# Value projections of the samples' tile in unsplit f32 over four column strips, gate rows from two 64-row halves, other homes for three weight slabs

## What was changed

The samples' tile becomes the first unit of each value slab and is computed from plain f32: the own tokens' scaled operand `ho` (32 tokens of it) against the unsplit slab in `raw`, the eight k tiles dealt to four column strips of 32 PSUM partitions. ScalarE copies the four strips to SBUF, and after the next unit one f32 matmul with `sel` (a stacked identity) adds them into bank 7, from where ScalarE copies values and gates. A `raw` place is now held until that unit has read it. Rows of gates contract 64 partitions at a time, and `dg` holds two heads' diagonals at half size. Slabs 31, 32 and 34 have other homes, the cosine and sine tables load later, and the first two places of the own weights swap.

```diff
@@ -78,10 +78,10 @@
 
 
 UNITS = [("km", c, h) for c in range(NC) for h in range(H)]
-UNITS += [("vm", i, t) for i in range(2) for t in range(TILES + 1)]
+UNITS += [("vm", i, t) for i in range(2) for t in (TILES,) + tuple(range(TILES))]
 for g_ in range(G):
     UNITS += [("ka", g_, c, half) for c in range(2 if g_ == 0 else 1) for half in range(2)]
-    UNITS += [("va", g_, t) for t in range(KEY_TILES[g_] + 1)]
+    UNITS += [("va", g_, t) for t in (KEY_TILES[g_],) + tuple(range(KEY_TILES[g_]))]
 N_ALL = len(UNITS)
 UNITS += [("qa", g, half) for g in range(G) for half in range(2)]
@@ -278,7 +278,13 @@
         past = put("past", [P, SEQ])
         put = overlay(TEMP, TEMP_END)
         k2 = put("k2", [P, 2, KA_N])
-        own_w = [place(f"own_w{i}", [P, TILE16], F32, RING + 4 * TILE16 * i) for i in range(OWN_RING)]
+        SILU = starts["k2"] + 8 * KA_N
+        sel = place("sel", [P, P], F32, SILU)
+        strips = place("strips", [P, V_W[0]], F32, SILU + 4 * P)
+        ident64 = place("ident64", [P, HD], F32, SILU + 4 * P + 4 * V_W[0])
+        assert SILU + 4 * P + 4 * V_W[0] + 4 * HD <= TEMP_END
+
+        own_w = [place(f"own_w{i}", [P, TILE16], F32, RING + 4 * TILE16 * (i if i > 1 else 1 - i)) for i in range(OWN_RING)]
         put = overlay(RING + 4 * TILE16 * OWN_RING, TEMP)
         sg = put("sg", [P, KT, 2, OWN])
         put = overlay(HS, ACTS)
@@ -452,17 +462,21 @@
 
         def halves_at(s):
 
-            if s in (2, S_KM - 1):
+            if s in (2, S_KM - 2, S_KM + 1):
                 return whx[:], wlx[:]
             j = s % 2 if s < 2 or s >= S_KM else (s - 1) % 2
+            if s == S_KM - 1:
+                j = 0
             w = 8 * V_W[0] if s == S_VM else TILE16
             return whi[:, j, 0:w], wlo[:, j, 0:w]
 
         def place_before(s):
 
-            if s == S_KM - 1:
+            if s == S_KM - 2:
                 return 2
-            return s - 3 if s in (3, 4, S_KM, S_KM + 1) else s - 2
+            if s == S_KM + 3:
+                return S_KM - 1
+            return s - 3 if s in (3, 4, S_KM - 1, S_KM, S_KM + 1) else s - 2
 
         def landings(s):
 
@@ -486,6 +500,22 @@
 
         def y_half(i):
             return slice(KT // 2 * i, KT // 2 * (i + 1))
+
+        def of_samples(n):
+
+            u = UNITS[n]
+            return (u[0] == "vm" and u[2] == TILES) or (u[0] == "va" and u[2] == KEY_TILES[u[1]])
+
+        SAMPLE_UNITS = [n for n in range(N_ALL) if of_samples(n)]
+        SAMPLE_OF = {slab_of(n): n for n in SAMPLE_UNITS}
+
+        def width_of(n):
+            return V_W[UNITS[n][1]] if UNITS[n][0] == "vm" else H * HD
+
+        def gate_diagonal(h):
+
+            o = 4 * (h % 2)
+            return dg[:, o:o + 4, :].rearrange("p a b -> p (a b)").rearrange("p (t s) -> p t s", t=TILES)
 
         own_total = htmp[:, 0, 0:OWN]
 
@@ -516,10 +546,12 @@
             for s in range(2, SPLIT_SLABS):
 
                 sp_.wait_ge(slab_ready, s - 1)
+                if s - 2 in SAMPLE_OF:
+                    sp_.wait_ge(proj_full, SAMPLE_OF[s - 2] + 1)
                 slab(s)
                 if s == S_KM + 3:
 
-                    sp_.wait_ge(acc_full, N_ACC)
+                    sp_.wait_ge(*slab_used(S_KM + 1))
                     sp_.dma_start(cost[:], cos_t).then_inc(tab_in, 16)
                     sp_.dma_start(sint[:], sin_t).then_inc(tab_in, 16)
                     sp_.dma_start(own_cos, cos_t[:, 0:OWN]).then_inc(tab_in, 16)
@@ -539,6 +571,7 @@
             stack_keys(0, KA_AT[1])
             sp_.wait_ge(slab_ready, SPLIT_SLABS)
             own_slab(0)
+            sp_.wait_ge(proj_full, SAMPLE_OF[SPLIT_SLABS - 1] + 1)
             own_slab(1)
             sp_.wait_ge(*emptied(INDEX[("ka", G - 1, 0, 1)]))
@@ -553,6 +586,7 @@
                 for g in range(G):
                     sp_.dma_start(k_out[:, g], kaT[:, :, KA_AT[g]:KA_AT[g] + OWN]).then_inc(stored, 16)
                     sp_.dma_start(v_out[:, g], va[:, VA_AT[g]]).then_inc(stored, 16)
+                sp_.wait_ge(samples_out, len(SAMPLE_UNITS))
                 sp_.dma_start(vs_out, va[0:T, VA_SAMPLE:VA_SAMPLE + G]).then_inc(stored, 16)
                 sp_.wait_ge(m_ready, 1)
                 sp_.dma_start(m_out, mq[:]).then_inc(stored, 16)
@@ -699,6 +733,29 @@
                                    act_lo[:, k, chunk(c)], k == 0, k == 1)
                     mm.then_inc(acc_full, 1)
 
+            def sample_unit(n):
+
+                w = width_of(n)
+                pe.wait_ge(ho_ready, KT)
+                for k in range(KT):
+                    j = k % 4
+                    mm = pe.matmul(ps[32 * j:32 * j + 32, n % 4, 0:w], ho[:, k, 0:32], raw[:, slab_of(n) % 2, k * w:(k + 1) * w],
+                                   start=(k < 4), stop=(k >= 4))
+                mm.then_inc(proj_full, 1)
+
+            def add_strips(n):
+                i = SAMPLE_UNITS.index(n)
+                if i == 0:
+                    pe.wait_ge(sel_ready, 1)
+                    pe.wait_ge(std_ready, 6)
+                else:
+                    pe.wait_ge(samples_out, i)
+                if i == 3:
+                    pe.wait_ge(w8_ready, 1)
+                pe.wait_ge(strips_out, i + 1)
+                w = width_of(n)
+                pe.matmul(ps[:, 7, P:P + w], sel[:], strips[:, 0:w], start=True, stop=True).then_inc(strips_full, 1)
+
             def unit_over_all(n):
 
                 u = UNITS[n]
@@ -708,6 +765,9 @@
                     pe.wait_ge(slab_ready, s + 1)
                 if n >= 4:
                     pe.wait_ge(*emptied(n - 4))
+                if of_samples(n):
+                    sample_unit(n)
+                    return
                 for k in range(KT):
                     if u[0] == "km":
                         pe.wait_ge(h_ready, 24 + 8 * u[1] + k + 1)
@@ -723,8 +783,7 @@
                     else:
                         w = V_W[u[1]] if u[0] == "vm" else H * HD
                         t = u[2]
-                        last = TILES if u[0] == "vm" else KEY_TILES[u[1]]
-                        toks = slice(0, P) if t == last else tile_at(t)
+                        toks = tile_at(t)
                         cl = slice(k * w, (k + 1) * w)
                         out = bank(n % 4, w)
                         pe.matmul(out, h_hi[:, k, toks], w_hi[:, cl], start=(k == 0), stop=False)
@@ -735,9 +794,8 @@
             def token_factors():
 
                 pe.wait_ge(rstd_ready, 6)
-                for t in range(TILES + 1):
-                    toks = slice(0, P) if t == TILES else tile_at(t)
-                    mm = pe.transpose(ps[:, 4 + t // 4, P * (t % 4):P * (t % 4) + P], every_rstd[:, toks], ident)
+                for t in range(TILES):
+                    mm = pe.transpose(ps[:, 4 + t // 4, P * (t % 4):P * (t % 4) + P], every_rstd[:, tile_at(t)], ident)
                 mm.then_inc(rt_full, 1)
 
             def forget_sums(t):
@@ -761,11 +819,14 @@
                 if h > 0:
                     pe.wait_ge(rows_used, h)
                 for i in range(2):
-                    mm = pe.matmul(bank(5 + i, 512), ones, dg[:, 4 * i:4 * i + 4, :].rearrange("p t s -> p (t s)"), start=True, stop=True)
+                    r = slice(HD * i, HD * i + HD)
+                    mm = pe.matmul(bank(5 + i, 512), con[r, C_ONES:C_ONES + P], gate_diagonal(h)[r].rearrange("p t s -> p (t s)"),
+                                   start=True, stop=True)
                 mm.then_inc(row_full, 1)
 
             def sample_rows():
                 pe.wait_ge(dg8_ready, 1)
+                pe.wait_ge(samples_out, 3)
                 pe.matmul(ps[:, 7, 0:H * T], con[0:T, C_ONES:C_ONES + P], dg8[:].rearrange("p h s -> p (h s)"), start=True, stop=True).then_inc(row8_full, 1)
 
             def maximum_rows():
@@ -995,15 +1056,19 @@
                     token_factors()
             for n in range(n_vm, n_vm + 2 * (TILES + 1)):
                 unit_over_all(n)
+                if of_samples(n - 1):
+                    add_strips(n - 1)
                 t = n - n_vm - (TILES + 1)
-                if t >= 3:
-                    for i in range(2 * (t - 3), min(2 * (t - 2), TILES + 1)):
+                if t >= 4:
+                    for i in range(2 * (t - 4), min(2 * (t - 3), TILES + 1)):
                         forget_sums(i)
             n = n_vm + 2 * (TILES + 1)
-            sample_at = INDEX[("va", 0, 5)]
+            sample_at = INDEX[("va", 0, 4)]
             rows_after = {n + 1: 0, n + 3: 1, n + 5: 2, n + 7: 3}
             for n in range(n, N_ALL):
                 unit_over_all(n)
+                if of_samples(n - 1):
+                    add_strips(n - 1)
                 if n in rows_after:
                     gate_row(rows_after[n])
                 if n == sample_at:
@@ -1158,6 +1223,14 @@
                     act.wait_ge(sums_scaled, u[1] + 1)
                 else:
                     act.wait_ge(proj_full, n + 1)
+                if n < N_ALL and of_samples(n):
```

(60 more changed lines are left out.)

## The computation

```python
D_MODEL, SEQ, DEC_SEQ, M_HEADS, M_DK, A_HPG, A_HD = 1024, 1024, 8, 4, 128, 4, 64
x = x + 0.5 * swiglu(rmsnorm(x, g_ffn1), w1_gate, w1_up, w1_down)
h = rmsnorm(x, g_mix)
z = h @ w_in
qm, km, vm, ig, fg, og, qa, ka, va, gm, ga = jnp.split(z, offs, axis=-1)
vm = vm.reshape(B, S, M_HEADS, M_DV)
ig_log = ig.astype(F32) + b_igate.astype(F32)
lf = jax.nn.log_sigmoid(fg.astype(F32) + b_fgate.astype(F32))
# inside the mLSTM scan
b = jnp.cumsum(lf, axis=-1)
log_w = jnp.where(causal, b[..., :, None] - b[..., None, :] + ig[..., None, :], -jnp.inf)
m_t = jnp.maximum(log_inter, jnp.max(log_w, axis=-1))
# dilated attention, three groups of heads (window, dilation)
va = va.reshape(B, S, A_HEADS, A_HD)
...
x = x + merged @ w_out
x = x + 0.5 * swiglu(rmsnorm(x, g_ffn2), w2_gate, w2_up, w2_down)
```

## Baseline

| | |
|---|---|
| time, median of 3 runs | 1227.71 us (1226.92 to 1272.97) |
| the profiled execution | 1225.36 us, span 1223.2 us |
| spans of the 8 cores | 1218.4 to 1223.2 us |
| granted TensorE clock | 0.996 to 0.997 on every core |
| TensorE matmuls busy | 1204.2 us, 98% of the span |
| VectorE busy | 450.8 us, 37% |
| GpSimd busy | 332.3 us, 27% |
| ScalarE busy | 216.0 us, 18% |
| chain that ended last, by engine | TensorE 93%, DMA 2%, VectorE 2%, ScalarE 1% |

### One profiled run, no edit

How to read it: one execution, slowest core, us unless ns; L and a number is a source line. 1 busy time by engine, 2 the same in 40 slices (tenths; PEclk the granted TensorE clock), 3 DMA queues, 4 the chain that set the end, 5 groups by cost and what they waited for, 6 DMA issues and landing times.

```text
span 1223.2 us, 18802 instructions; the slowest of 8 cores (1218.4 to 1223.2 us)
## 1 busy us (share of the span) xinstructions
PE 1204.2 (98%) x8310; PEld 1178.1 (96%) x8310; DVE 450.8 (37%) x833; ACT 216.0 (18%) x474; POOL 332.3 (27%) x112
## 2 busy tenths in 40 slices
PE   8899999999999999999999999999999999999998
PEld 7799999999999999999999999999989999799997
DVE  5752423324242423333242435820462411432211
ACT  6510001010101000010101013414112422320011
POOL 0542225234234234243243256522113000000000
PEclk9899999999999999999999999999999999999999
DMA  9220100211101111111001021111114793289974
GB/s 265 90 70 1 70 35 35 70 35 39 66 35 46 58 35 61 43 35 70 35 35 70 35 70 36 65 35 38 68 35 131 246 314 126 83 260 285 285 239 167
DMA packets 20784, 116.67 MB, mean 95 GB/s; under 512 B 2616, under 2 KB 5048, under 8 KB 7904
## 3 DMA queue, kind: packets, MB, share of 16 engines
q1 hardware_dynamic: 20704, 115.49, 29.0%
HBM read 112.03 MB, written 1.73 MB: 93 GB/s over the span
## 4 chain that ended last, share of the span: by engine, by line
PE 93%; DMA 2%; DVE 2%; ACT 1%; issue 1%; POOL 1%; SPq 0%; DVEq 0%; POOLq 0%
PE ps L633 22%; PE ps L635 22%; PE ps L634 22%; PE ps L794 15%; PE ps L730 2%; PE ps L732 2%; PE ps L731 2%; DMA own_w<-ownw 1%; DMA x<-xT 1%; PE ps L833 1%; PE ps L901 1%; PE ps L818 1%; ACT wT L1307 1%; PE ps L890 0%; PE ps L764 0%
## 5 line engine op out<-in xcount | busy, mean ns | idle before, releaser
L633 PE MATMUL ps<-h_hi,whi 128*128 128x344 f32 (+2 forms) x1216 | 391.3, 322 | 6.9 <-issue 5.6
L635 PE MATMUL ps<-h_hi,wlo 128*128 128x344 f32 (+2 forms) x1216 | 388.3, 319 | 0.0
L634 PE MATMUL ps<-h_lo,whi 128*128 128x344 f32 (+2 forms) x1216 | 388.1, 319 | 0.0
L633 PEld LDWEIGHTS ps<-h_hi,whi 128*128 128x128 f32 x1216 | 229.2, 188 | 9.8 <-issue 7.1
L634 PEld LDWEIGHTS ps<-h_lo,whi 128*128 128x128 f32 x1216 | 228.9, 188 | 0.7 <-issue 0.2
L635 PEld LDWEIGHTS ps<-h_hi,wlo 128*128 128x128 f32 x1216 | 229.1, 188 | 0.0
L610 POOL TENSOR_TENSOR whi<-raw,con 128x2048 fp32r<-128x2048 f32 x31 | 111.6, 3600 | 423.6 <-PE ps L635 423.5
L614 POOL TENSOR_TENSOR wlo<-raw,whi 128x2048 fp32r<-128x2048 f32 (+1 forms) x38 | 175.2, 4610 | 120.2 <-ACT whi L1288 117.8
L1450 DVE SCALAR_TENSOR_TENSOR x<-ps,x 128x344 f32<-128x344 f32 x264 | 135.9, 516 | 94.0 <-PE ps L635 94.0
L1434 DVE TENSOR_TENSOR ps<-ps,rstd 128x688 f32<-128x688 f32 x66 | 58.2, 882 | 293.4 <-PE ps L635 293.3
L635 PE MATMUL ps<-act_hi,wlo 128*128 128x344 f32 x432 | 138.8, 321 | 0.0
(11 more groups left out here) (272 smaller groups left out, 1201.8 us busy)
## 6 DMA issues: line engine op xcount, KB each, us to landing
own_w<-ownw SPq DMA_DIRECT2D x55, 1024.0 KB, 5.9
raw<-ffn SPq DMA_DIRECT2D x31, 1024.0 KB, 4.9
raw<-mixw SPq DMA_DIRECT2D x9, 1024.0 KB, 4.8
x<-xT SPq DMA_DIRECT2D x2, 1376.0 KB, 16.0
x<-xT SPq DMA_DIRECT2D x4, 344.0 KB, 7.9
kc<-kc_in SPq DMA_DIRECT2D x1, 1152.0 KB, 13.5
vc<-vc_in SPq DMA_DIRECT2D x1, 1152.0 KB, 18.8
raw<-mixw SPq DMA_DIRECT2D x1, 1056.0 KB, 4.8
```

What stands on the lines that cost most here:

```text
L633: pe.matmul(out, w_hi, x_hi, start=start, stop=False)
L634: pe.matmul(out, w_hi, x_lo, start=False, stop=False)
L635: return pe.matmul(out, w_lo, x_hi, start=False, stop=stop)
```

## Measured

New time over old: 0.9954, so close to no change.

| | before | after |
|---|---|---|
| median time | 1227.32 us (6 runs) | 1221.85 us (6 runs) |
| profiled execution | 1225.36 us | 1219.64 us |
| span of the slowest core | 1223.2 us | 1217.5 us |
| mean of the 8 spans | 1221.2 us | 1214.1 us |
| TensorE busy, slowest core | 1204.2 us | 1198.7 us |

The ratio is 0.9954, with a 95% interval of 0.9943 to 0.9965, or 5.6 us faster by the ratio (5.5 us by the medians). One of the six runs of each kernel was in the slower state of the chip (1272.97 and 1332.05 us), and the ratio goes by the other five. The forecast was 1224 us, in a range of 1216 to 1231 us.

The account below looks back on a forecast made before the run. TensorE was taken as the bound: 14.4 us removed, less 2.2 us additions and 9 us strips, plus 1.7 us gates, about 4.9 us saved; about 1 us lost, 3.9 us net, from 1227.7 to about 1224 us, range 1216 to 1231 us.

Parts of the forecast that it names:

- What is removed: In the samples' tile on TensorE, five value units of 24 matmuls go, 2.9 us each, 14.4 us saved.
- The strip matmuls: Samples' units on TensorE: 40 f32 matmuls add 9 us; 17.2 us one after the other, 4.3 us side by side.
- The adding matmuls: After the samples' units, five f32 matmuls of 256 columns that add the strips cost TensorE 2.2 us.
- The gate rows: On TensorE, partly overlapping 64-row halves may cut a row from 1.72 to 1.3 us, 1.7 us over four.
- The new homes and the later slab loads: In slab placement and loading, both should only use slack; no gain or loss was booked.
- What is given back: At the third gate row and the start of the own tokens' weights, about 1 us of the saving is lost.
- third gate row: TensorE already waits there for VectorE; dg is halved to about 1 us, but TensorE arrives sooner.
- The own weights: On the SyncE queue, their loads start after key stacking, so shortening the last units gains 0.7 us at most there.

## Afterwards

### Why the prediction held in direction and range, and which of its steps missed

The kernel became 5.6 us faster (ratio 0.9954; medians 1227.3 and 1221.9 us), and 1224 us had been forecast, a gain of 3.9 us. The main cause is that four column strips of TensorE work side by side: a samples' unit is eight f32 matmuls in 1.07 us, and the same eight in a single strip took 3.64 us. With a single strip and all else as changed, the kernel took 1233.0 us, more than before the change.

**What is removed** was right: five units of 24 split matmuls, 2.9 us each, 14.4 us. TensorE was busy without gaps there, so the time came off the end.

**The strip matmuls** were the term that missed. The forecast gave them 9 us in all, on the argument that an f32 matmul is two passes on one strip and one queue lets mainly neighbours overlap. Measured were five groups of 1.07 us, 5.4 us in all. Without overlap it is 18.2 us, near the 17.2 us forecast for that case, so the price of one matmul was right and the overlap mis-sized: 3.4 times, not 1.9 times. The forecast had worked out 4.3 us for strips that all run side by side, and that bound was the better guide. The Trainium skill, in TensorEngine Tiling (Array Packing), section Key Properties, says that tiles operate independently of one another, and its table under Theoretical Speedup has up to a factor of 4 for a small side of at most 32; by that the 17.2 us would have been 4.3 us, an estimate. The measured 1.07 against 3.64 us agrees with the independence and falls a little short of the factor.

**The adding matmuls** were put at 2.2 us. From the stages, five samples' tiles got 6.6 us cheaper in all (7.4 us from slab 35 to 42 on core 4, less 2.4 us for the gate rows, plus the new 1.6 us wait), where the forecast's terms gave 3.2 us. With 14.4 us removed and 5.4 us of strips, 2.4 us are left for the additions and what they delay; this is a remainder of the other figures, not measured by itself.

**The gate rows** were put at 1.7 us saved by partial overlap. With full rows put back alone, the two slabs that hold them took 2.4 us more on cores at the full clock, 0.3 us of it waits for VectorE. Direction and mechanism were right, and the size somewhat low; a row's group is 1.13 us instead of 1.88 us.

**The new homes and the later slab loads** were said to use slack only. The homes took away a wait of TensorE of 0.87 us on each core, which is back with the old homes put back alone: before, GpSimd could split slab 31 only when slab 29's last use freed its place, and TensorE needed it one pair later. That wait stood in the trace before the change. The later loads were not all slack: on core 1 the load of the last slab was issued 1.4 us after GpSimd had read the place, since the samples' unit had to read it too (0.02 us on core 2 before), and TensorE then waited 0.3 us for VectorE's low half of that slab; no other core had this wait.

**What is given back** was put at 1 us, at the third gate row and at the own weights. TensorE's wait of 0.4 us ahead of the third row vanished instead. The halved diagonal isn't the reason: with full rows put back alone the wait is gone too, and the diagonal is done 1.1 us early. In the new order VectorE begins its work for it 0.3 us earlier, and the full diagonal takes 1.23 us instead of 1.94 us; why is open. The own weights behaved as forecast: their third slab was issued 0.7 us after TensorE had begun the queries on core 1, and that stage grew from 20.57 to 20.82 us on the mean core, and to 21.68 us on core 1, the slowest. The large loss was another one: the samples' gate row stood one full unit closer behind the fourth head's row. The loops count positions from the unit of the first prompt tile, and that is now the second of its slab, so all gate rows came one unit later while the samples' row stayed. VectorE, which must take a maximum over 1,024 elements and prepare the diagonals in between, was not ready: TensorE idled for 1.6 us on every core. On six of the eight cores 3.4 us at half clock followed, which cost another 1.2 to 1.5 us. With the samples' row put one unit later in the queue the idle time went, no core had the half clock there, and the kernel took 1217.2 us (ratio to the kernel before 0.9921, 0.9904 to 0.9938).

**The sum.** On core 4, with the full clock in these slabs: 6.6 us from the samples' tiles, 2.4 us from the gate rows, 0.9 us from the homes, less 1.6 us of waiting, 8.3 us. The mean core gained 7.1 us: the half clock behind the wait took 1.0 us of it (slab 38 lasted 25.40 us on the mean core and 24.37 us at the full clock), the longer queries 0.25 us. The slowest core gained 5.7 us. That is core 1 after the change, and it had more against it: 1.3 us in slab 38, 1.3 us in the queries, and 1.4 us in a second stretch at half clock near 1044 us, which two of the eight cores have in either kernel. That the forecast came within 2.2 us of the median is in part luck, as its errors partly cancel: the strips were too dear, the gate rows and the homes too small, the loss too small and in another place.

### What to carry to other kernels

A tile of which only a few rows are used is worth a narrow stationary operand over several column strips, even in an operand type that costs more per matmul: price it by full overlap of the strips, and measure one strip beside four. When a unit in a queue becomes cheap or moves, recount what stands between each producer on another engine and its consumer, in time and not in units; here a gap of 1.6 us cost itself and, on most cores, a stretch at half clock behind it. A wait of under 1 us that stands on all cores in the trace is a saving to be booked before the change is sized, not slack.

### What the runs showed that was not expected

- A short idle time can bring the half clock. In the four kernels of this case with the wait of 1.6 to 1.8 us at the samples' gate row, 19 of 32 cores had about 3.4 us at half clock right behind it (6 of 8, 3, 3 and 7); in the one without the wait none of 8, nor any of 8 in the kernel before, whose wait in these slabs is 0.4 us. Each kernel was profiled in one execution. Why some cores escape is open. The Trainium skill, in TensorE: Matmul & The Clock Gate, section What's actually happening, says that the gate follows how busy the engine has been recently; that the stretch went with the idle time agrees.
- The slowest core decides, and which one that is changes with the half-clock stretches: the full gate rows cost 2.4 us in every core's stages and 0.5 us in the median time, within the interval. For effects of 2 us the stages of undisturbed cores said more than the medians.
- A plain f32 matmul with a 128 by 128 stationary operand delays the one behind it: after a gate row of 1,024 columns the first split matmul lasted 0.73 us with full rows and 0.44 us with half rows, where its neighbours took 0.33 us. A group's time up to the next start is therefore less than it costs.
